# A streaming trunk with a retrieved expert layer: stages on TensorE and VectorE cut into pieces, with one row taken between two pieces

**Profile.** The page is one execution under the profiler, slowest core; times in us unless marked ns, Lnnn a source line. Parts: engine busy times, 40 slices in busy tenths (PEclk is TensorE's granted clock), DMA queues, the critical chain, the costliest instruction groups (busy, mean ns, idle before and its releaser), DMA issues.

```text
span 3582.5 us, 28559 instructions
## 1 busy us (share of the span) xinstructions
PE 2446.3 (68%) x9498; PEld 996.1 (28%) x9498; DVE 2261.9 (63%) x6062; ACT 233.0 (7%) x446; POOL 2128.8 (59%) x2184
## 2 busy tenths in 40 slices
PE   6243076778667866778876638677887775477788
PEld 5242041314231431315332206231432431111111
DVE  4698965685658553586567795558648759644400
ACT  1001000000000000001010000000010000000000
POOL 0144466676657645576567554557666756677765
PEclk9676589999989878899999875989999987799999
DMA  5267688999899998997998997889899989999999
GB/s 220 71 231 286 226 333 335 350 409 363 321 343 409 358 359 345 363 409 278 345 365 289 354 328 276 328 347 409 309 336 344 341 316 357 371 408 410 409 403 364
DMA packets 331614, 1201.67 MB, mean 335 GB/s; under 512 B 40898, under 2 KB 41290, under 8 KB 329418
## 3 DMA queue, kind: packets, MB, share of 16 engines
q0 software_dynamic: 313344, 1140.99, 83.9%
q1 hardware_dynamic: 18122, 58.85, 4.3%
HBM read 1188.82 MB, written 10.87 MB: 335 GB/s over the span
## 4 chain that ended last, share of the span: by engine, by line
DVE 27%; PE 22%; POOL 20%; DMA 20%; issue 9%; ACT 2%; SPq 0%; DVEq 0%; POOLq 0%; ACTq 0%
POOL rows L508 20%; DMA rows<-in_expert_v,idsT 11%; DVE rows L1137 10%; DMA rows<-in_expert_u,ids 9%; PE acc L813 7%; PE psB L759 4%; PE psB L674 4%; PE psA L664 3%; DVE work L896 3%; PE psA L674 2%; DVE work L971 2%; DVE work L969 2%; DVE work L977 2%; DVE work L1010 1%; DVE work L1015 1%
## 5 line engine op out<-in xcount | busy, mean ns | idle before, releaser
L813 PE MATMUL acc<-rows,strip 128*32 128x512 f32 x4352 | 1676.7, 644 | 558.4 <-DMA rows<-in_expert_v,idsT 554.0
L1137 DVE CUSTOM_DVE_ANT_0 rows<-rows,psH 128x1024 f32<-128x1024 f32 x1088 | 1297.1, 1219 | 881.2 <-DMA rows<-in_expert_u,ids 857.0
L508 POOL DMA_INDIRECT rows<-in_expert_u,ids x1088 | 1061.7, 976 | 734.4 <-issue 295.6
L508 POOL DMA_INDIRECT rows<-in_expert_v,idsT x1088 | 1065.8, 980 | 700.6 <-PE acc L813 373.4
L813 PEld LDWEIGHTS acc<-rows,strip 128*32 128x32 f32 x4352 | 336.2, 114 | 1805.8 <-DMA rows<-in_expert_v,idsT 1010.5
L896 DVE SCALAR_TENSOR_TENSOR work<-zbuf,chan,work 128x128 f32<-128x128 f32 (+1 forms) x900 | 222.1, 325 | 1.6 <-DVE work L917 1.3
L759 PE MATMUL psB<-hT,w_q_sb 128*128 128x128 f32 x1280 | 161.6, 292 | 33.3 <-DVE hT L881 33.3
L759 PEld LDWEIGHTS psB<-hT,w_q_sb 128*128 128x128 f32 x1280 | 158.1, 207 | 50.7 <-DVE hT L881 40.6
L674 PEld LDWEIGHTS psA<-hT,w_in_sb 128*128 128x128 f32 x1280 | 162.4, 211 | 15.4 <-issue 15.4
L674 PE MATMUL psA<-hT,w_in_sb 128*128 128x128 f32 (+1 forms) x1280 | 165.4, 294 | 0.0
L664 PE MATMUL psA<-w_out_sb,yT 128*128 128x512 f32 x320 | 159.9, 652 | 5.4 <-issue 5.4
(11 more groups left out here) (144 smaller groups left out, 1247.4 us busy)
## 6 DMA issues: line engine op xcount, KB each, us to landing
w_in_sb<-in_w_in SPq DMA_DIRECT2D x8, 2176.0 KB, 18.7
rows<-in_expert_u,ids POOLq DMA_INDIRECT x1088, 6.8
rows<-in_expert_v,idsT POOLq DMA_INDIRECT x1088, 7.3
w_out_sb<-in_w_out SPq DMA_DIRECT2D x2, 4096.0 KB, 16.2
w_q_sb<-in_w_q SPq DMA_DIRECT2D x2, 4096.0 KB, 24.1
x_out<-x_mid SPq DMA_DIRECT2D x10, 512.0 KB, 6.9
x_mid<-x_mix SPq DMA_DIRECT2D x8, 512.0 KB, 6.8
x_mid<-x_out SPq DMA_DIRECT2D x6, 512.0 KB
```

The lines of the kernel that those rows point to most:

```text
L508: nc.gpsimd.indirect_dma_start(out=rows[:, j, :], out_offset=None, in_=table[:, :], in_offset=bass.IndirectOffsetOnAxis(ap=index, axis=0))\
L813: last = nc.tensor.matmul(acc[LS * a:LS * (a + 1), half:half + 512], strip[:, first:first + LS], rows[:, at % RING, half:half + 512], star ...
L1137: nc.vector.tensor_tensor_reduce(rows[:, j, :], rows[:, j, :], psH[:, :], 1.0, 0.0, ALU.mult, ALU.add, dots[:, n % 2, r:r + 1]).then_inc(s ...
```

**Old kernel.**

- median of 3 runs: 3581.01 us (3576.47 to 3585.61)
- profiled execution: 3584.54 us, span 3582.5 us
- busy: PE, DVE, POOL, ACT: 2446.3, 2261.9, 2128.8, 233.0 us
- granted TensorE clock, mean: 0.879 of full speed
- row queue: 1140.99 MB, 83.9% of 16 engines' span
- taking rows of expert_v (L813, PE): 1676.7 us busy
- taking rows of expert_u (L1137, DVE): 1297.1 us busy

**Computes.**

```python
def mixer(h, ...):
    p = h @ w_in                                     # 1024 x 2176
    u_pool, c_val, c_gate, s_h, s_b, s_c = jnp.split(p, cuts, axis=-1)
    y_a = pool_mixer(u_pool, ...)                    # window means, w_pool
    zc = causal_depthwise(c_val * sigmoid(c_gate))   # 31 taps
    y_b = silu(layer_norm(zc + b_dw, ln_g, ln_b))
    y_c = s_b * causal_depthwise(s_c * s_h)          # 3 taps
    return concatenate([y_a, y_b, y_c]) @ w_out

def peer(h, w_q, sub_keys, expert_u, expert_v):
    q = (t @ w_q).reshape(T, 8, 2, 64)
    s = einsum('thpd,hpnd->thpn', q, sub_keys)
    # top 16 of each half, top 16 of their 256 sums: ids, and gates = softmax
    act = gelu(einsum('td,thkd->thk', xb, expert_u[ids]))
    return einsum('thk,thkd->td', gates * act, expert_v[ids])

for l in range(2):
    x = x + mixer(rms_norm(x, g_mix[l]), ...)
    x = x + peer(rms_norm(x, g_ffn[l]), ...)
y = rms_norm(x, g_final)
```

**Patch.** The generators `mixer`, `taps`, `top16` and others on TensorE and VectorE now hand back control (`yield`) between pieces of a stage, and the loop takes one row at each such place. The rows that are left follow the stage. The order of the fetches (`FETCHES`) is unchanged: `U_END` is empty, so `ended(n, 0)` gives item n - 1 as before. Three smaller things go with it: the turned coefficients move from `psB[:, 512:]` to the last 128 columns of `psA`, the wait for them moves from TensorE's first projection to ScalarE's first use of `psA`, and ScalarE lays out a group of coefficients in the tick ahead of the one that takes the group's first row.

```diff
+U_END = {}
     def groups_at(n, tick):
-        now = [(v, i) for _, v, i in v_at(n, tick)]
-        out = [(v, 0) for v, i in now if i == 0]
-        return out + [(v, i // GROUP + 1) for v, i in now if i % GROUP == 0 and i + GROUP < width(v)]
+        after = v_at(n, tick + 1) if tick + 1 < TICKS else v_at(n + 1, 0)
+        return [(v, i // GROUP) for _, v, i in after if i % GROUP == 0]
...
+                    if m >= 2:
+                        act.wait_ge(s_cT, m - 1)
                     rms_std(xb[:, :], psA[:, :], 0, P, s_std1)
...
-                nc.scalar.copy(coefT[:, n % 2, 0:width(n)], psB[:, 512:512 + width(n)]).then_inc(s_cT, 1)
+                nc.scalar.copy(coefT[:, n % 2, 0:width(n)], psA[:, SPARE:SPARE + width(n)]).then_inc(s_cT, 1)
...
# TensorE
-                if tick == PROJ_A + 1:
-                    project(m, psB, 0, range(4, 8)).then_inc(s_pA, 1)
...
+                for first, dst, o, made in ((PROJ_A, psB, 0, s_pA), (PROJ_B, psA, D, s_pB)):
+                    if tick in (first, first + 1):
+                        for k in range(4 * (tick - first), 4 * (tick - first) + 4):
+                            last = project(m, dst, o, k)
+                            if k < DC8 - 1:
+                                yield
...
                     last.then_inc(s_mean, 1)
+                    yield
                     pe.wait_ge(s_yp, m + 1)
-                    project_out(m, (0, 1, 5), True, False)
+                    project_out(m, 0, True, False)
+                    yield
+                    project_out(m, 1, False, False)
+                    yield
+                    project_out(m, 5, False, False)
...
# (SCALE and W_OUT likewise)
# queries, after each k of four
+                        if k < DC8 - 1:
+                            yield
...
# scores, ahead of each half
+                        yield
                         pe.wait_ge(s_qT, 2 * m + 1 + q)
...
                     if n + 1 < ITEMS:
-                        mixer(n + 1, tick)
-                    tokens = v_at(n, tick)
+                        for _ in mixer(n + 1, tick):
+                            if tokens:
+                                add_tokens([tokens.pop(0)])
...
# VectorE: taps
                 for k in some:
+                    if k % 3 == 2:
+                        yield
...
# (one or two places each in NORM, CONV, pool_windows, short_conv, top16, experts, finish_routing)
                 if tick == CENTRE:
+                    yield
                     dve.wait_ge(s_mean, m + 1)
...
                 if tick == SCALE:
+                    yield
                     dve.wait_ge(s_lstd, m + 1)
...
                     nc.vector.tensor_tensor(xb[:, :], psA[:, :], xb[:, :], ALU.add).then_inc(s_x1, 1)
+                    yield
                     dve.wait_ge(s_std2, m + 1)
...
                 if tick == FFN_H:
+                    yield
                     dve.wait_ge(s_t2, m + 1)
...
-                    now = u_at(n, tick)
-                    for _, _, r in now[:len(now) // 2]:
-                        take_row(n, r)
+                    picked = u_at(n, tick)
                     if n + 1 < ITEMS:
-                        mixer(n + 1, tick)
-                    for _, _, r in now[len(now) // 2:]:
+                        for _ in mixer(n + 1, tick):
+                            if picked:
+                                take_row(n, picked.pop(0)[2])
+                    for _, _, r in picked:
                         take_row(n, r)
```

More of the change, by code:

```diff
@@ L101, in u_at @@
     def u_at(n, tick):
-        return [("u", n, r) for r in share(0, TICKS, 0, picks(n), tick)] if 0 <= n < ITEMS else []
+        return [("u", n, r) for r in share(0, U_END.get(n, TICKS), 0, picks(n), tick)] if 0 <= n < ITEMS else []
     def v_at(n, tick):
@@ L134, in groups_at, with ended @@
     def groups_at(n, tick):
-        now = [(v, i) for _, v, i in v_at(n, tick)]
-        out = [(v, 0) for v, i in now if i == 0]
-        return out + [(v, i // GROUP + 1) for v, i in now if i % GROUP == 0 and i + GROUP < width(v)]
+        after = v_at(n, tick + 1) if tick + 1 < TICKS else v_at(n + 1, 0)
+        return [(v, i // GROUP) for _, v, i in after if i % GROUP == 0]
     assert [g for n in range(ITEMS + 1) for tick in range(TICKS) for g in groups_at(n, tick)] == GROUPS
+    def ended(n, tick):
+        if tick == 0 and 0 < n <= ITEMS and U_END.get(n - 1, TICKS) == TICKS:
+            return [n - 1]
+        return [n] if n < ITEMS and tick and U_END.get(n) == tick else []
     def loads_at(n, tick):
@@ L234, in build @@
         psA, psB, psH, acc = ps("psA"), ps("psB"), ps("psH"), ps("acc")
+        SPARE = 1024 - P
         def tri(ap):
@@ L624, in _ @@
                 for tick in range(TICKS):
-                    if tick == 0 and 0 < n <= ITEMS:
-                        gelu_of(n - 1)
-                        keep_coefficients(n - 1)
+                    for v in ended(n, tick):
+                        gelu_of(v)
+                        keep_coefficients(v)
                     for i, v in norms_at(n, tick):
@@ L658, in turn_keys, with project_out, project @@
                 last.then_inc(s_ktT, 1)
-            def project_out(m, chunks, start, stop):
+            def project_out(m, c, start, stop):
                 pe.wait_ge(s_wout, 16 * (layer(m) + 1))
[L662 to L665, removed]
+                for half in (0, 512):
+                    last = nc.tensor.matmul(psA[:, half:half + 512], yT[:, c, :], w_out[:, c, half:half + 512],
+                                            start=start, stop=stop)
                 if stop:
                     last.then_inc(s_mix, 1)
[L669 to L676, removed]
+            def project(m, dst, first, k):
+                pe.wait_ge(s_win[k // 2], 16 * (layer(m) + 1))
+                for c in range(DC8):
+                    o = first + c * P
+                    last = nc.tensor.matmul(dst[:, c * P:c * P + width(m)], w_in[:, k, o:o + P], hT[:, k, 0:width(m)],
+                                            start=k == 0 and c % 4 == 0, stop=k == DC8 - 1, skip_group_check=True)
                 return last
@@ L695, in mixer @@
                         pe.wait_ge(s_hist, samples(m))
-                    if m:
-                        pe.wait_ge(s_cT, m - 1)
-                    project(m, psB, 0, range(4))
-                if tick == PROJ_A + 1:
-                    project(m, psB, 0, range(4, 8)).then_inc(s_pA, 1)
[L701 to L704, removed]
+                for first, dst, o, made in ((PROJ_A, psB, 0, s_pA), (PROJ_B, psA, D, s_pB)):
[4 more added lines that the diff above has]
+                                yield
+                        if tick == first + 1:
+                            last.then_inc(made, 1)
                 if tick == PROJ_C:
@@ L734, in mixer @@
                 if tick == SCALE:
-                    project_out(m, (6, 7), False, False)
+                    project_out(m, 6, False, False)
+                    yield
+                    project_out(m, 7, False, False)
                 if tick == W_OUT:
@@ L744, in mixer @@
                         pe.wait_ge(s_yr, samples(m))
-                    project_out(m, (2, 3, 4), False, True)
+                    project_out(m, 2, False, False)
+                    yield
+                    project_out(m, 3, False, False)
+                    yield
+                    project_out(m, 4, False, True)
                 if tick == NORM2:
@@ L794, in turn_coefficients @@
                         r = slice(q * LS, (q + 1) * LS)
-                        last = nc.tensor.matmul(psB[r, 512:512 + LS], coef[r, 0:SPICK], ident[r, r], start=True, stop=True)
+                        last = nc.tensor.matmul(psA[r, SPARE:SPARE + LS], coef[r, 0:SPICK], ident[r, r], start=True, stop=True)
                 else:
-                    last = turn(psB[:, 512:512 + P], coef[:, :])
+                    last = turn(psA[:, SPARE:SPARE + P], coef[:, :])
                 last.then_inc(s_cturn, 1)
@@ L821, in _ @@
             for tick in range(TICKS):
-                mixer(0, tick)
+                for _ in mixer(0, tick):
+                    pass
             for n in range(ITEMS + 1):
                 for tick in range(TICKS):
[L825 to L829, removed]
+                    if tick == 0 and n < ITEMS:
+                        turn_h(n)
+                    for v in ended(n, tick):
+                        turn_coefficients(v)
+                    tokens = v_at(n, tick)
                     if n + 1 < ITEMS:
-                        mixer(n + 1, tick)
-                    tokens = v_at(n, tick)
+                        for _ in mixer(n + 1, tick):
+                            if tokens:
+                                add_tokens([tokens.pop(0)])
                     some = 2 if n == ITEMS else 1
@@ L988, in top_keys @@
                     dve.wait_ge(s_nso, 48 * state_count(m))
```

(38 more changed lines are left out.)

**Predicted.** The prediction took the kernel as bound by how evenly ten row buffers come free, then by transfers. Six full items at 16 us and three lighter at about 8 made 120 us of gain, giving 3460 us (3340 to 3560).

**After the run.** The kernel now needs 1.4% more time.

The changed kernel is slower: 3632.74 us (3630.92 to 3640.34, six runs) against 3582.53 us (3576.47 to 3589.04, six runs) for the kernel before in the same comparison. The ratio is 1.0142, 95% interval 1.0128 to 1.0156, so it loses about 50 us.

What follows compares the result with a forecast made beforehand.

Steps and rivals of the forecast that it cites:

- The change adds no arithmetic and takes none away.: Whole kernel: work stays equal; rows merely go between pieces of blocks, so buffers come free after one or two pieces.
- Order alone cannot shorten its work.: Projections at 290 GB/s: about 20 us per item lost over 70 us, but TensorE never idle, so next to no gain.
- the 120 us that were forecast: Gain from buffers freed earlier: 6 x 16 us plus about 8 for each of three lighter items.
- the two gaps that TensorE's blocks were to give back: Output projection and queries, at 69 and 95 GB/s: 8.3 and 7.7 us lost per item, ten estimated to come back.
- six items were called full: Six of nine overlapped items were said to carry full rows of both tables, winning 16 us each.
- the short items were to win about 8 us each: The three lighter overlapped items were each counted as winning about 8 us.
- the range that was forecast: Whole-kernel time of 3340 to 3560 us, around 3460; chance 0.87 for faster.
- The way it was said to end slower: Unlanded rows ahead of pieces, VectorE holding buffers while awaiting TensorE: some 10 us per item, 3670 us; chance of slower 0.08.

**Why the prediction was wrong.**

**The main cause.** Cutting TensorE's stages into pieces with a single row of expert_v between two takes the rows apart, and rows that stand apart no longer overlap on TensorE. Four successive tokens write four different 32-partition quarters of the accumulator, and their matmuls run at the same time when nothing stands between them: twelve matmuls of three tokens took 1.86 us in the kernel before, and four matmuls of one token between two pieces took 1.83 us in the changed kernel. TensorE's busy time for these rows rose from 1676.7 to 1861.8 us. Two runs show it as the cause. With all rows of a tick taken together at the first place between pieces, and all else as changed, the kernel took 3535.39 us, 1.3% faster than before. With whole stages but successive tokens put into the same quarter, it took 3756.81 us, 4.9% slower, and the twelve matmuls took 5.27 us.

The Trainium skill, in "TensorEngine Tiling (Array Packing)", section "Key Properties", says that different tiles can execute loads of weights and matmuls in parallel, and that changing the tiling mode drains TensorE. The trace agrees with the first: 5.27 against 1.86 us is a factor of 2.8 for three tiles. Of the second it shows only a bound: a token that shares its quarter takes 5.27 / 3 = 1.76 us among its like and 1.83 us alone between pieces, and sixteen matmuls of a stage take 1.98 us behind a row and 1.79 us behind another piece. So what the rows show of a drain is by estimate some 0.1 us at each change between the matmuls of a row and those of a stage, against 1.21 us per token (1.83 less 1.86 / 3) lost with the overlap. With overlap taken out of both kernels, the pieces still added 37.3 us to the rows' busy time (2034.2 to 2071.5 us).

**"The change adds no arithmetic and takes none away."** True, and not enough: this is the step that failed. From equal work the prediction took equal busy time. The cost of a row depends on its neighbours, and the change moves neighbours. It could have been read beforehand: in the trace of the kernel before, the chain of waits has a single row of four matmuls in 1.92 us and three rows, twelve matmuls, in 1.86 us, and the function `place()` puts token i into quarter i % 4.

**"Order alone cannot shorten its work."** Where TensorE has no idle time, the prediction counted next to nothing. Order cannot shorten that work but it can lengthen it, and that is where the loss fell: in the two short items (32 rows of expert_u and 88 of expert_v each). Through the projections of the first of them the chain of waits now stays on TensorE for 60 us. The two went from 206.5 and 206.0 us to 239.1 and 242.8, 69.4 us in all, against a net loss of 49.3 us between the two traces.

**The gain from an earlier release.** There is such a gain, but less than half of the 120 us that were forecast, and mostly not where it was sought. With a tick's rows taken together the kernel wins about 49 us, at the mean granted clock of before (0.879). About 35 of them are there with TensorE's stages whole and only VectorE's in pieces (3548.83 us; the smaller changes of the diff, such as the new place of the coefficients, are in that run too). Of the two gaps that TensorE's blocks were to give back, the one at the output projection was spread over its neighbours: over 40 us the core moved 307 GB/s before and 290 after. The one at the queries did shrink: over 60 us, 304 GB/s before and 351 after. And a shorter wait for TensorE was nearly taken up by another: with a tick's rows taken together GpSimd's wait for TensorE fell by 110.5 us (455.0 to 344.5), and its wait for VectorE rose by 105.0 (286.6 to 391.6).

One part of the error in size is a miscount: six items were called full, but of the items that overlap a mixer only four take 128 rows of each table; two take 72 of expert_v, two are short, and the first has none. Another is a sign: the short items were to win about 8 us each and even with a tick's rows together lost 8 (206.5 to 215.0, and 206.0 to 214.3). That this run, at 3535.39 us, lies inside the range that was forecast does not bear out the sum.

**The way it was said to end slower.** The prediction named rows that have not landed ahead of a piece, and VectorE waiting with fewer rows taken. That is not the main cause. With only VectorE in pieces the kernel took 3548.83 us, 0.9905 of before; with only TensorE in pieces 3650.07 us, 1.0185. In the short items VectorE's pieces do cost something: these took 233.2 and 230.6 us with only TensorE in pieces, 5.9 and 12.2 less than with both, and 221.6 and 216.2 us with only VectorE in pieces, 15.1 and 10.2 more than before. Which wait makes this part is not shown.

**What may have hidden part of the loss.** In the item that starts near 1198 us, TensorE was granted 0.58 of full speed at 1260 to 1270 us in the kernel before, and 1.00 in the changed one, wholly busy in both. Over its projections, 1210 to 1280 us, the clock rose from 0.65 to 0.99 and the transfers from 293 to 320 GB/s. That item won 11.7 us, although its rows overlapped less (215.5 us busy before, 239.4 after). With a tick's rows taken together it took 399.7 us and won 22.8, at a mean clock of 0.87 against 0.84 before and 0.91 in the changed kernel, so a win there does not need the changed kernel's clock; how much the clock gave is not separated by any run.

**What to carry to other kernels.**

Before work is interleaved on TensorE, look whether its matmuls overlap each other: in the chain of waits, compare the length of one group of them alone with that of several in a row, and see which partitions of PSUM successive ones write. If they do, the unit to interleave is the whole pack, here four tokens, and not one row. Taking the pack at the first place between pieces won 1.3% where single rows lost 1.4%. Most of that win, 1.0%, was there with TensorE's stages whole and only VectorE's cut, so each engine's pieces are worth a run of their own. And a gap in the transfers is judged over the whole stretch: a window of 10 us that rose from 69 to 250 GB/s stood in a stretch of 40 us that moved less than before.

**What the runs showed of the hardware.**

Matmuls that write different 32-partition quarters of PSUM overlapped in float32 with all 128 input partitions and 512 columns: three tokens in three quarters took 1.86 us, in one quarter 5.27 us, and one lone token between pieces of a stage 1.83 us.

The granted clock of a wholly busy TensorE was not the same for all orders. At corresponding places, 40 to 60 us after the start of the item that begins near 1198 us in the kernel before, it was 0.59 in the kernel before and when only VectorE was in pieces, 0.61 with the tick's rows taken together, 0.83 with whole stages and all successive tokens in one quarter, and 1.00 in all three kernels with single rows between pieces. These are averages over windows of 20 us of the two levels, 1.2 and 2.4 GHz; from 1270 to 1280 us in the kernel before the figure was 0.50, the lower level, with 10.00 us busy. The value is not steady: the windows on either side read 0.82 and 0.59 in the kernel before, 0.88 and 0.82 with the tick's rows together. In the windows named, TensorE was busy throughout (20.00 us) in the kernel before:

```profile
1238.00:1258.00 20.00, 20.00 (x102) 14.58 (x105) 7.53 (x14) 0.25 (x1) 8.98 (x10) 0.59 0.88 328
```

and in the changed kernel:

```profile
1237.00:1257.00 20.00, 20.00 (x104) 11.31 (x102) 9.03 (x21) 0.34 (x2) 9.56 (x11) 1.00 0.85 295
```

The Trainium skill, in "TensorE: Matmul & The Clock Gate", section "What's actually happening", has the lower clock as the default and after idle time. Here the engine counts as busy, though the ends of matmuls are modelled, and no run settles what lowered it.
